# Splitting seven out-projection chunks, grouping token parts by columns, and loading cached keys and values during K

**Profiler page.** One profiled execution on the slowest core, in us unless ns is written; L12 is line 12 of the kernel. 1 busy time (PEld: TensorE's weight loads), 2 busy tenths in 40 slices (PEclk: granted clock), 3 DMA queues, 4 the chain that ended last, 5 costly groups with the idle time before them and its releaser, 6 DMA issues.

```text
span 378.1 us, 7463 instructions; the slowest of 8 cores (375.4 to 378.1 us)
## 1 busy us (share of the span) xinstructions
PE 362.9 (96%) x2897; PEld 333.7 (88%) x2897; DVE 246.4 (65%) x481; ACT 202.3 (54%) x435; POOL 45.7 (12%) x93
## 2 busy tenths in 40 slices
PE   7899999999999999999999999999999999999992
PEld 6797787889999998878895999999999999989881
DVE  1658989987988764857454514157676676668773
ACT  2377554318455658496565210356656665756551
POOL 0033030000200000000000000213221223330111
PEclk9999999999999999999999999999999999999997
DMA  7998467506800002999999528988999999999801
GB/s 160 328 347 276 132 167 214 190 0 178 267 3 0 2 1 57 267 333 327 297 308 349 130 91 233 274 281 235 296 285 294 273 296 287 300 286 311 273 2 61
DMA packets 24994, 79.52 MB, mean 210 GB/s; under 512 B 4088, under 2 KB 5240, under 8 KB 24448
## 3 DMA queue, kind: packets, MB, share of 16 engines
q1 hardware_dynamic: 24816, 78.92, 68.2%
q10 hardware_dynamic: 144, 0.14, 0.2%
HBM read 77.43 MB, written 1.62 MB: 209 GB/s over the span
## 4 chain that ended last, share of the span: by engine, by line
PE 74%; DVE 12%; ACT 6%; DMA 4%; issue 2%; SPq 0%; POOL 0%; DVEq 0%; ACTq 0%
PE bank L1317 28%; PE bank L1371 13%; PE bank L1307 9%; PE bank L1551 5%; DVE flo L1207 4%; PE bank L1466 2%; PE bank L1554 2%; PE bank L1457 2%; PE bank L1543 2%; PE bank L1445 2%; PE bank L1478 2%; DMA x<-in_x 2%; ACT fhi L884 2%; PE bank L1493 2%; DMA ring<-in_wstream 2%
## 5 line engine op out<-in xcount | busy, mean ns | idle before, releaser
L1317 PE MATMUL bank<-h,ring 128*128 128x140 f32 (+1 forms) x544 | 73.7, 292 | 0.2 <-DVE h L992 0.2
L1317 PEld LDWEIGHTS bank<-h,ring 128*128 128x128 f32 x544 | 70.9, 190 | 1.1 <-issue 0.5
L1317 PE MATMUL bank<-xn,ring 128*128 128x140 f32 x512 | 63.1, 283 | 0.0
L1317 PEld LDWEIGHTS bank<-xn,ring 128*128 128x128 f32 x512 | 61.7, 190 | 0.0
L1207 DVE TENSOR_TENSOR flo<-ring,fhi 128x1024 bf16<-128x1024 f32 x31 | 38.2, 1263 | 9.8 <-ACT fhi L884 9.8
L1060 DVE SCALAR_TENSOR_TENSOR c_sb<-u_sb,prm,c_sb 128x170 f32<-128x170 f32 x120 | 39.0, 393 | 0.0
L884 ACT ACTIVATE fhi<-ring 128x1024 fp32r<-128x1024 f32 x31 | 31.3, 1047 | 2.8 <-DMA ring<-in_wstream 2.7
L1371 PE MATMUL bank<-hhi,whi 128*128 128x384 f32 (+1 forms) x96 | 31.5, 328 | 0.0
L1371 PE MATMUL bank<-hhi,wlo 128*128 128x384 f32 (+1 forms) x96 | 31.3, 326 | 0.0
L1371 PE MATMUL bank<-hlo,whi 128*128 128x384 f32 (+1 forms) x96 | 31.3, 326 | 0.0
L1551 PE MATMUL bank<-gparts,fhi 128*128 128x276 f32 x176 | 29.9, 305 | 1.3 <-POOL gparts L626 0.6
(11 more groups left out here) (191 smaller groups left out, 629.4 us busy)
## 6 DMA issues: line engine op xcount, KB each, us to landing
ring<-in_wstream SPq DMA_DIRECT2D x117, 512.0 KB, 6.3
xst<-in_xw SPq DMA_DIRECT2D x8, 512.0 KB, 5.5
ck<-in_ck SPq DMA_DIRECT2D x4, 1024.0 KB, 12.3
cv<-in_cv SPq DMA_DIRECT2D x4, 1024.0 KB, 14.0
x<-in_x SPq DMA_DIRECT2D x2, 400.0 KB, 6.3
prm<-in_prm SPq DMA_DIRECT2D x1, 767.5 KB, 9.2
x<-in_x SPq DMA_DIRECT2D x1, 560.0 KB, 11.9
ring<-in_wstream SPq DMA_DIRECT2D x2, 256.0 KB, 7.0
```

Source lines behind the costliest of these rows:

```text
L1317: mm = pe.matmul(out_of(name)[:, at:at + n], chunk(c, k), x[:, k, :], start=(k == 0), stop=(k == KT - 1))
```

**Timings so far.**

| what | value |
|---|---|
| time, median of 3 | 381.15 us |
| the profiled execution's own time | 380.04 us |
| its span on the slowest core | 378.1 us |
| TensorE matmuls busy | 362.9 us (96%) |
| VectorE busy | 246.4 us (65%) |
| ScalarE busy | 202.3 us (54%) |
| mean DMA rate | 210 GB/s |
| TensorE's waits for a DMA, whole span | 2.0 us, 2 times |
| granted TensorE clock, cores 0 to 7 | 0.995 to 0.997 |

**Reference program.**

```python
h = rmsnorm(x, norm1_g)
proj = h @ w_in + b_in
q, k, v, glu_a, glu_b, g_attn, g_conv = jnp.split(proj, SPLITS, axis=-1)
q, k = rmsnorm(q, q_norm_g), rmsnorm(k, k_norm_g)            # per head of 64
a = attend(q, k, v).reshape(b, t, ATTN_W) @ w_attn_out       # stick-breaking; samples also read cached k, v
u = glu_a * jax.nn.sigmoid(glu_b)
c, new_conv = causal_dwconv(u, conv_buf, dw_w, dw_b)
c = jax.nn.silu(layernorm(c, cn_g, cn_b)) @ w_conv_out + b_conv_out
x = x + (jax.nn.sigmoid(g_attn) * a + jax.nn.sigmoid(g_conv) * c) @ w_out      # "mix" @ w_out
up, new_ffn = causal_dwconv(rmsnorm(x, norm2_g) @ w_up, ffn_buf, ffn_dw_w, ffn_dw_b)
gate, val = jnp.split(up, 2, axis=-1)
x = x + (jax.nn.silu(gate) * val) @ w_down
y = rmsnorm(x, final_g)
```

**Patch.** The high and low token parts become three tiles each, one for each column group, and K runs through all four head pairs of a group before the next group. The memory of a finished group takes cached keys and values while K goes on. The out chunks o1 to o7 are split as chunks of up are, with high and low parts of the mix, and the out products use banks 2 to 5 in turn. The diff, cut to its core:

```diff
+OUT_SPLIT = list(range(1, KT))
+SOUT = len(OUT_SPLIT)
+SUP = SOUT + len(UP_SPLIT)
+SPLIT = [W_OUT + n for n in OUT_SPLIT] + [W_UP + 2 * i + 1 for i in UP_SPLIT] + list(range(W_DOWN, NCHUNK))
...
-CACHE_AT = {W_GATE + 8: [0], W_GATE + 10: [4], W_GATE + 12: [1], W_GATE + 14: [5], W_CONV: [2], W_CONV + 1: [6], W_CONV + 2: [3],
-            W_CONV + 3: [7]}
+CACHE_AT = {W_GATE + 10: [("ck", 3)], W_GATE + 14: [("cv", 0, 1), ("cv", 13, 16)]}
+CACHE_IN_K = {0: [("ck", 0), ("cv", 1, 7)], 1: [("ck", 1), ("ck", 2), ("cv", 7, 13)]}
...
-        out[f"o{n}"] = [2 + n % 2]
+        out[f"o{n}"] = [2 + n % 4]
...
-        hhi = place("hhi", [P, KT, TW], F32R, zone=zk)
-        hlo = place("hlo", [P, KT, TW], F32R, zone=zk)
+        hhi = [place(f"hhi{g}", [P, KT, c1 - c0], F32R, zone=zk) for g, (c0, c1) in enumerate(KGROUPS)]
+        hlo = [place(f"hlo{g}", [P, KT, c1 - c0], F32R, zone=zk) for g, (c0, c1) in enumerate(KGROUPS)]
...
+        def k_cols(j):
+            return j % PAIRS, KGROUPS[j // PAIRS]
...
             for c in range(15, NCHUNK):
                 if c == W_GATE + 8:
+                    for g, pieces in CACHE_IN_K.items():
+                        ready(sp, f"k{PAIRS * g + PAIRS - 1}")
+                        for piece in pieces:
+                            load_cache(*piece)
                     sp.wait_ge(qk_done, 4 * PAIRS)
...
# GpSimd
+            for n in range(KT):
+                pool.wait_ge(mix_done, n + 1)
+                pool.tensor_copy(xb[:, n, :], mixc[:, n, :]).then_inc(mb_done, 1)
# ScalarE
             def evacuate(names):
                 for name in names:
+                    if name == "os":
+                        ready(act, f"z{EARLY}")
+                        ffn_hi(0)
+                        ffn_hi(1)
...
             for n in range(KT):
+                act.wait_ge(mix_done, n + 1)
+                act.activation(xparts[:, n, 0, :], mixc[:, n, :], ACT.Copy).then_inc(mhi_done, 1)
+            ffn_hi(2)
+            ffn_hi(3)
+
+            for n in range(KT):
+                if n + 3 in range(4, SOUT):
+                    ffn_hi(n + 3)
                 act.wait_ge(x1_done, n + 1)
...
# VectorE
+            def mix_lo(n):
+                dve.wait_ge(mhi_done, n + 1)
+                dve.tensor_tensor(xparts[:, n, 1, :], mixc[:, n, :], xparts[:, n, 0, :].bitcast(F32), ALU.subtract).then_inc(mlo_done, 1)
+
             for n in range(KT - 1):
                 conv_gated(n)
+            dve.wait_ge(w_done, NU)
+            ffn_lo(0)
+            ffn_lo(1)
             masked_out()
...
                 if n:
                     mix_add(dve, n - 1)
+                if n > 1:
+                    mix_lo(n - 2)
             mix_add(dve, KT - 1)
+            mix_lo(KT - 2)
+            mix_lo(KT - 1)
...
+            ffn_lo(2)
             for n in range(KT):
                 ready(dve, f"o{n}")
-                dve.tensor_tensor(x1[:, n, :], out_of(f"o{n}")[:, 0:CN], x140[:, n, :], ALU.add).then_inc(x1_done, 1)
+                if n not in OUT_SPLIT:
+                    dve.tensor_tensor(x1[:, n, :], out_of(f"o{n}")[:, 0:CN], x140[:, n, :], ALU.add).then_inc(x1_done, 1)
+                else:
+                    dve.tensor_tensor(x1[:, n, :], out_of(f"o{n}")[:, 0:CN], x140[:, n, :], ALU.add).then_inc(x1_half, 1)
+                    dve.wait_ge(x1_half, OUT_SPLIT.index(n) + 1)
+                    dve.tensor_tensor(x1[:, n, :], out_of(f"o{n}")[:, CN:2 * CN], x1[:, n, :], ALU.add).then_inc(x1_done, 1)
+                if n + 3 < SOUT:
+                    ffn_lo(n + 3)
# TensorE
-                m, (c0, c1) = j // 3, KGROUPS[j % 3]
+                m, (c0, c1) = k_cols(j)
...
-                pe.wait_ge(qk_done, PAIRS + 3 * (pair + 1))
+                pe.wait_ge(qk_done, 3 * PAIRS + pair + 1)
...
+            def split_project(name, c, x, xlow, made):
+                pe.wait_ge(fhi_done, c + 1)
+                for k in range(KT):
+                    if made:
+                        pe.wait_ge(mlo_done, k + 1)
+                    high_parts(out_of(name)[:, 0:2 * CN], c, k, x[:, k], k == 0)
+                pe.wait_ge(flo_done, c + 1)
+                if made:
+                    pe.wait_ge(mb_done, KT)
+                for k in range(KT):
+                    mm = low_parts(out_of(name)[:, 0:CN], c, k, xlow[:, k, :], k == KT - 1)
+                return mm
+
             for n in range(KT):
                 bank_free(pe, f"o{n}")
-                done(project(f"o{n}", W_OUT + n, mixc, CN, 0, None if n else mix_done), f"o{n}")
+                if n in OUT_SPLIT:
+                    done(split_project(f"o{n}", OUT_SPLIT.index(n), xparts, xb, n == OUT_SPLIT[0]), f"o{n}")
+                else:
+                    done(project(f"o{n}", W_OUT + n, mixc, CN, 0, None if n else mix_done), f"o{n}")
```

More of the change, by code:

```diff
@@ L61 @@
 UP_SPLIT = list(range(3, NF - 2, 2))
-SUP = len(UP_SPLIT)
-SPLIT = [W_UP + 2 * i + 1 for i in UP_SPLIT] + list(range(W_DOWN, NCHUNK))
+OUT_SPLIT = list(range(1, KT))
+SOUT = len(OUT_SPLIT)
+SUP = SOUT + len(UP_SPLIT)
+SPLIT = [W_OUT + n for n in OUT_SPLIT] + [W_UP + 2 * i + 1 for i in UP_SPLIT] + list(range(W_DOWN, NCHUNK))
 NPART = 5
@@ L68 @@
 XN_PARTS = [(0, 1), (1, 4), (4, KT)]
-HI_IN = [[UP_SPLIT.index(i + 2)] if i + 2 in UP_SPLIT else [] for i in range(NF)]
+HI_IN = [[SOUT + UP_SPLIT.index(i + 2)] if i + 2 in UP_SPLIT else [] for i in range(NF)]
 HI_IN[-3], HI_IN[-2], HI_IN[-1] = [SUP], [SUP + 1], [SUP + 2]
-LO_IN = [[UP_SPLIT.index(i + 1)] if i + 1 in UP_SPLIT else [] for i in range(NF)]
+LO_IN = [[SOUT + UP_SPLIT.index(i + 1)] if i + 1 in UP_SPLIT else [] for i in range(NF)]
 LO_IN[-2], LO_IN[-1] = [SUP], [SUP + 1]
@@ L332, in build @@
         xg2 = place("xg2", [P, KT, CN], zone=zf)
-        xn = place("xn", [P, KT, CN], zone=zf)
-        y_sb = nc.alloc_sbuf_tensor_at("y_sb", [P, KT, CO], F32, offset=zf[0] - 4 * KT * CN)
         sq1 = place("sq1", [P, 2, CN], zone=zf)
@@ L337, in build @@
         fhi = place("fhi", [P, NPART, KT * P], F32R, zone=zf)
-        flo = place("flo", [P, NPART, KT * P], BF16, zone=zf)
+        assert zf[0] <= at_k + 4 * PAIRS * PAST
+        xn = place("xn", [P, KT, CN], zone=zf)
+        y_sb = nc.alloc_sbuf_tensor_at("y_sb", [P, KT, CO], F32, offset=zf[0] - 4 * KT * CN)
+        z_end = [nc.sbuf_usable_end // 32 * 32 - 2 * NPART * KT * P]
+        flo = place("flo", [P, NPART, KT * P], BF16, zone=z_end)
         assert zf[0] <= at_k + 4 * PAIRS * PAST + 4 * (PAST // P) * AW
@@ L353, in build @@
         mrs = place("mrs", [P, 2 * S0], zone=zf)
+        assert zf[0] <= z_end[0] - 2 * NPART * KT * P
         xc = c_sb
@@ L379, in build @@
         lsig_done, aff_done, cs_done = sem("lsig_done"), sem("aff_done"), sem("cs_done")
+        mhi_done, mlo_done, mb_done, x1_half = sem("mhi_done"), sem("mlo_done"), sem("mb_done"), sem("x1_half")
         mixc_add, mixc_done, mixa_done, mix_done = sem("mixc_add"), sem("mixc_done"), sem("mixa_done"), sem("mix_done")
@@ L418, in cols_of, with tokens @@
             return P if t < NT - 1 else DEC
+        def tokens(x, c0, c1):
+            g = [g for g, (first, last) in enumerate(KGROUPS) if first <= c0 < last][0]
+            return x[g][:, :, c0 - KGROUPS[g][0]:c1 - KGROUPS[g][0]]
+        def k_cols(j):
+            return j % PAIRS, KGROUPS[j // PAIRS]
         def chunk(c, tile=0, n=P):
@@ L440, in part_free @@
                 c -= NPART
+                if c < SOUT:
+                    ready(eng, f"o{OUT_SPLIT[c]}")
+                    return
                 if c < SUP:
-                    ready(eng, f"upg{UP_SPLIT[c]}")
+                    ready(eng, f"upg{UP_SPLIT[c - SOUT]}")
                     return
@@ L524, in _, with load_cache @@
                 load_x(t)
+            def load_cache(what, b0, b1=None):
+                if what == "ck":
+                    sp.dma_start(ck[:, b0, :], a["ck"][b0]).then_inc(ck_in, 16)
+                else:
+                    sp.dma_start(cv[:, b0:b1, :], a["cv"][P * b0:P * b1, :].rearrange("(b p) f -> p b f", p=P)).then_inc(cv_in, 16)
             for c in range(15, NCHUNK):
                 if c == W_GATE + 8:
+                    for g, pieces in CACHE_IN_K.items():
+                        ready(sp, f"k{PAIRS * g + PAIRS - 1}")
+                        for piece in pieces:
+                            load_cache(*piece)
                     sp.wait_ge(qk_done, 4 * PAIRS)
@@ L530, in _ @@
                     sp.dma_start(o["u_tail"].rearrange("p (m n) -> p m n", m=CT), u_sb[:, :, :]).then_inc(u_stored, 16)
[L531 to L536, removed]
+                for piece in CACHE_AT.get(c, ()):
+                    load_cache(*piece)
                 if c == W_CONV:
@@ L677, in hi @@
                 act.wait_ge(h_done, i + 1)
-                act.activation(hhi[:, :, P * t:P * t + n], xst[:, i % 3, :, 0:n], ACT.Copy).then_inc(hhi_done, 1)
```

(59 more changed lines are left out.)

**Effect.** Change in run time: -0.57%.

The changed kernel takes 379.34 us (median of 4 runs, 379.22 to 379.44) against 381.17 us: a ratio of 0.9943, 95% interval 0.9922 to 0.9963. That is 1.83 us less, with 1.4 to 3.0 us inside the interval; the ratio is estimated by itself and is not the quotient of the two medians (0.9952), so by the ratio it would be 2.2 us. In some executions the cores of one die show a lower granted clock and the kernel takes longer, and the ratios leave such runs out. The profiled execution took 379.29 us, with a span of 377.2 us on the slowest core.

A forecast was written before the change was run, and what follows sets the result against it. The prediction took TensorE to set the time where the change acts: 2.7 us saved by seven split out chunks, less 0.8 us for a later norm, leaves 1.9 us saved, hence 379.2 us, range 378.0 to 380.6 us.

The forecast's parts named there:

- regrouping the token parts and loading the cache during K would bring nothing: Regrouped token parts and earlier cached loads: matmul number and sizes unchanged, TensorE's DMA waits long before K; counted as zero.
- a split saves 0.39 us a chunk, 2.7 us in all: Out stage, TensorE: a whole chunk costs 1.92 us, a split one 1.53 us; seven splits take 2.7 us less.
- VectorE would fall behind: Out stage: VectorE needs about 1.9 us a chunk against TensorE's 1.53, lags some 2 to 3 us, then catches up.
- this would take back 0.8 us: End of out stage: last x1 about 0.8 us later behind the last product, and the norm waits for it.
- the later stages shift with it: Up and down stages: they follow TensorE's release of the ring and shift with the 1.9 us that stay.
- The feared outcome: Out stage: low parts come late, seven products run at VectorE's 1.9 us, norm a further 1.5 us late; about 382.6 us.

**Why the prediction was right in time and wrong in two of its terms.**

**The cause.** The kernel is faster because the split form of seven of the eight out products takes TensorE less time: 1.60 us a chunk in place of 1.91. The eight products went from 15.25 to 13.06 us, on the path of an engine that waits for nothing there; with the out chunks whole and all else of the change kept, the kernel took as long as before (ratio 0.9993, 0.9980 to 1.0006), and with four chunks split in place of seven it gained 1.2 us by the ratio. The forecast was 379.2 us, the time is 379.34 us.

The Trainium skill, "FP8 and Floating Point Precision", section "TensorE Precision Notes", says that a true float32 product takes four passes through the array. The trace agrees: four times 140 columns at the 2.4 GHz level, which the granted clock of 1.00 in this stretch is, would be 233 ns by that rule, an estimate, and a whole chunk's 15.25 / 8 = 1.91 us is 238 ns for each of its eight tiles. A split chunk has 280 + 140 columns a tile in the trace, three sets of 140 in place of these four, but takes 1.60 / 1.91 = 0.84 of the time and not 0.75. The last section tells where a part of the rest goes, 0.06 us; the remainder is not explained here.

**That regrouping the token parts and loading the cache during K would bring nothing: right.** The loads put back behind K, with the split kept, gave a ratio of 0.9949 (0.9935 to 0.9963), no different from the whole change at 0.9943; with the grouping and the loads kept and the out chunks whole it was 0.9993. The sign was in the profile before: TensorE's two waits for a DMA, 2.0 us in all, were over by 10.2 us, and K begins at 92.03 us.

**That a split saves 0.39 us a chunk, 2.7 us in all: wrong in size.** It saves 0.31 us, 2.2 us in all. The forecast took the two costs from the chain of waits of the up stage, where each split chunk lies between whole ones: 5.77 us for three whole chunks, and 1.53 us for the split one. The larger error is in the 1.53 us. It holds behind a whole chunk, as the first split out chunk shows too (1.03 + 0.51 us of the chain), but the other six out chunks follow a split one, and there the chain gives 1.09 + 0.51 = 1.60 us. The smaller one is in the 5.77 us: such a border falls where the chain passes from one line's matmuls to the next, and whole chunks standing alone take 15.25 / 8 = 1.91 us each, not 1.92. The trace of the kernel before had better numbers. The period of the up stage, 1.53 + 5.77 = 7.30 us, less three times 1.906 leaves 1.58 us for a split chunk with all that it costs its neighbours. The down stage already ran split chunks behind one another, with 138 columns of tokens in place of 140, and its chain had 1.58 us for one (start us, us, what):

```profile
357.32 1.07 PE bank L1551 x8
358.38 0.51 PE bank L1554 x8
```

**That VectorE would fall behind: right; that this would take back 0.8 us: wrong.** It did fall behind, by up to 2.6 us: the sum of the fifth chunk ended at 242.68 + 0.30 = 242.98 us, and TensorE had gone on to the sixth at 240.34 us. Its turn for a split chunk was 1.74 us where 1.9 us had been forecast: from start to start the two additions took 0.60 us, not 0.65, and the low part 1.14 us, not 1.26, as instructions begin before the recorded end of the one ahead (the low part at 237.79 us, the addition until 237.83 us). But it had caught up before the end, and waited 0.96 us for the last product. The last sum ended 246.02 - 245.18 = 0.84 us behind the start of the first up product, against 0.50 us before, and these 0.34 us are the second addition that a split chunk needs (245.38 to 245.72), not a backlog.

The 0.34 us cost next to nothing. The matmul of the norm does not start when the last sum is there: it stands behind the first up product in TensorE's order, and that takes 1.9 us more. Before, the sum of squares was complete at 248.49 + 0.48 = 248.97 us and its matmul started at 249.46 us, a slack of 0.49 us; now the two are 246.93 and 247.13 us, a slack of 0.20 us. From the start of the first up product to upv1 the time went from 4.47 to 4.53 us only, and 0.05 of that is the first up product itself, which takes 2.12 us behind low products in place of 2.07. The forecast had the path wrong here: it took the norm to wait for VectorE's last sum, and the norm waited for its turn on TensorE.

**The two misses nearly cancel, which is luck.** 2.7 - 0.8 = 1.9 us was forecast for the stage; 2.2 - 0.06 = 2.1 us was measured. So the forecast time came within 0.14 us with a saving 0.5 us too large and a price 0.7 us too large. The kernel's 1.83 us, with 1.4 to 3.0 us inside the interval, does not contradict either.

**That the later stages shift with it: right.** The final norm's reciprocal starts 2.2 us earlier as a mean of the cores, so the saving passes unchanged through the up and down stages.

**The feared outcome, that each low part comes after TensorE wants it and the out products run at VectorE's pace: not met.** The last low part was done at 241.21 + 1.23 = 242.44 us, and the products that use it began at 244.67 us, 2.2 us later. VectorE's pace reached TensorE only where banks were short, and then through the sums: with two banks in turn in place of four, TensorE waited for a sum to free a bank and then followed at about 1.7 us a chunk; the stage lost 1.1 us of its gain and the kernel had a ratio of 0.9968.

**What to carry to other kernels.**

Price a kind of work in the order in which it will run: here a split chunk took 1.54 us behind a whole one and 1.60 us behind a split one, and a trace often has both orders somewhere. Where two kinds alternate, take the period of the pair and subtract the other kind as measured where it stands alone; borders within the chain of waits need not be the ends of chunks. When a helper engine falls behind the engine that sets the time, ask whether it has caught up by its last result, and what stands between that and the next use: a product queued ahead can hide a delay, and enough result banks keep the lag from reaching back. Of a change with several parts, the part that shortens work on the engine that does not wait is the one to price; an earlier load is worth only the wait that ended with it.

**What had not been expected of the hardware.**

The step from low products to the next high ones costs time of its own. Within a run the trace has the high products, of 280 columns, start about 130 ns apart and the low ones, of 140 columns in bfloat16, about 62 ns: eight of each would be 1.54 us, which is what a split chunk takes behind a whole one. Behind a split one it is 1.60 us: there the first high product starts 0.03 us after the last low one, but the second only 0.22 us after the first. Why the step costs 0.06 us is not shown. It is a fifth of what a split saves.

The mean DMA rate of the attention stage fell from 247 GB/s (core 4, 143.5 to 224.6 us) to 169 GB/s (core 0, 143 to 224 us) as cached loads moved into K, and the time from the first matmul of K to the first attention product stayed what it was but for 0.2 us: 224.60 - 92.03 = 132.57 us before, 224.42 - 91.69 = 132.73 us after.
